# Six more weight buffers for the first 16 experts, and the feed-forward up tiles as one product of 512 columns and one of 256 per strip

**Profiler page.** How to read it: one execution, slowest core, us unless ns; L and a number is a source line. 1 busy time by engine, 2 the same in 40 slices (tenths; PEclk the granted TensorE clock), 3 DMA queues, 4 the chain that set the end, 5 groups by cost and what they waited for, 6 DMA issues and landing times. The chain is left out here.

```text
span 2959.4 us, 45725 instructions
## 1 busy us (share of the span) xinstructions
PE 2819.3 (95%) x18389; PEld 2056.7 (69%) x18389; DVE 1219.8 (41%) x1621; ACT 951.5 (32%) x1213; POOL 67.3 (2%) x130
## 2 busy tenths in 40 slices
PE   7989999999999999899999999999999999999998
PEld 5764444333343434399888988899899789989898
DVE  2553111111111111154584736545544864555544
ACT  2321111111111111154431645444543433463543
POOL 3010000000000000010000000100100000000000
PEclk9988999999999999999999999999999999999999
DMA  8586999999999999975443623555665345434552
GB/s 276 187 308 270 417 418 417 419 417 418 418 418 418 417 418 417 405 225 186 123 127 115 192 94 128 167 185 170 187 207 177 103 120 158 128 114 158 180 191 76
DMA packets 321680, 737.65 MB, mean 249 GB/s; under 512 B 14216, under 2 KB 234944, under 8 KB 283664
## 3 DMA queue, kind: packets, MB, share of 16 engines
q1 hardware_dynamic: 316784, 726.71, 66.9%
q0 software_dynamic: 4768, 9.12, 1.3%
HBM read 734.73 MB, written 1.05 MB: 249 GB/s over the span
## 5 line engine op out<-in xcount | busy, mean ns | idle before, releaser
L1475 PE MATMUL ps<-u_upper,w_lower 128*128 128x256 f32 x1984 | 523.8, 284 | 0.6 <-DVEq L2385 0.6
L465 PE MATMUL ps<-arena,ring 128*128 128x256 f32 x2304 | 510.9, 382 | 1.2 <-DVE arena L447 1.2
L465 PEld LDWEIGHTS ps<-arena,ring 128*128 128x128 f32 x2304 | 436.0, 191 | 62.6 <-issue 3.6
L1475 PE MATMUL ps<-u_upper,w_upper 128*128 128x256 f32 x1408 | 401.4, 285 | 3.4 <-DVE u_lower L1883 3.4
L1475 PE MATMUL ps<-u_lower,w_upper 128*128 128x256 f32 x1408 | 400.2, 284 | 0.0
L1877 DVE TENSOR_TENSOR w_lower<-ring,w_upper 128x2048 fp32r<-128x2048 f32 x128 | 293.3, 2292 | 216.2 <-ACT w_upper L1842 216.2
L1512 PE MATMUL ps<-arena 128*64 128x512 f32 x1632 | 366.2, 599 | 13.9 <-DMA arena<-in_exp_w_up 13.9
L1475 PEld LDWEIGHTS ps<-u_upper,w_lower 128*128 128x128 f32 x1984 | 368.8, 193 | 1.4 <-DVEq L2385 1.4
L1628 DVE TENSOR_SCALAR arena<-ps 128x512 f32<-128x512 f32 x34 | 23.5, 692 | 790.3 <-PE ps L1512 790.3
L1842 ACT ACTIVATE w_upper<-ring 128x2048 fp32r<-128x2048 f32 x128 | 244.8, 1913 | 196.4 <-PE ps L1475 196.4
L1512 PEld LDWEIGHTS ps<-arena 128*64 128x64 f32 x1632 | 110.2, 137 | 252.6 <-issue 198.6
(11 more groups left out here) (582 smaller groups left out, 3371.1 us busy)
## 6 DMA issues: line engine op xcount, KB each, us to landing
arena<-in_exp_w_up SPq DMA_DIRECT2D x204, 1024.0 KB, 20.3
ring<-in_exp_w_down SPq DMA_DIRECT2D x136, 1024.0 KB, 22.4
ring<-in_w_in SPq DMA_DIRECT2D x75, 1024.0 KB, 5.8
ring<-in_exp_w_up SPq DMA_DIRECT2D x68, 1024.0 KB, 24.1
ring<-in_ffn_w_gate SPq DMA_DIRECT2D x44, 1024.0 KB, 5.4
ring<-in_ffn_w_up SPq DMA_DIRECT2D x44, 1024.0 KB, 5.4
ring<-in_ffn_w_down SPq DMA_DIRECT2D x44, 1024.0 KB, 4.9
ring<-in_ada_w SPq DMA_DIRECT2D x24, 1024.0 KB, 10.5
```

The lines of the kernel that those rows point to most:

```text
L465: ins = nc.tensor.matmul(bank(b, 2, TOK)[:, m, :], w[:, k, m * P:(m + 1) * P], rhs[:, k, :], start=(k == 0 and (part is None or (part == 0 ...
L1475: ins = nc.tensor.matmul(out_, w_ if w_is_lhs else x_, x_ if w_is_lhs else w_, start=start and n == 0, stop=stop and n == 2, skip_group_ch ...
```

**Old kernel.**

| what | value |
|---|---|
| time of the profiled execution | 2961.03 us |
| its span | 2959.4 us |
| TensorE busy | 2819.3 us (95%) |
| VectorE busy | 1219.8 us (41%) |
| ScalarE busy | 951.5 us (32%) |
| DMA over the span | 737.65 MB, 249 GB/s |
| upper part of a weight tile, ScalarE (L1842) | 1913 ns, 128 times |
| lower part of a weight tile, VectorE (L1877) | 2292 ns, 128 times |
| three-pass products, up tiles (L1475, 256 columns) | 284 to 285 ns each |
| three-pass products, down tiles (L1475, 512 columns) | 389 to 391 ns each |

**Reference program.**

```python
def moe(h, router_w, router_b, w_up, b_up, w_down, b_down):
    logits = (xt @ router_w + router_b).astype(jnp.float32)
    top_vals, top_idx = lax.top_k(logits, TOP_K)
    gates = jax.nn.softmax(top_vals, axis=-1)
    ...
    # each expert: up (1024 -> 2 x 1024), clipped gate and linear halves, down (1024 -> 1024)

def swiglu(x, w_gate, w_up, w_down):
    return (jax.nn.silu(x @ w_gate) * (x @ w_up)) @ w_down

def second_block(x, ...):
    h = x
    for i in range(DEPTH_2):                       # DEPTH_2 is 2
        f = swiglu(rmsnorm(h, ffn1_pre_g[i]), ffn1_w_gate[i], ffn1_w_up[i], ffn1_w_down[i])
        h = h + 0.5 * rmsnorm(f, ffn1_post_g[i])
        ...                                        # the mixer
        f = swiglu(rmsnorm(h, ffn2_pre_g[i]), ffn2_w_gate[i], ffn2_w_up[i], ffn2_w_down[i])
        h = h + 0.5 * rmsnorm(f, ffn2_post_g[i])
    return h
```

**Modification.** For the first 16 experts there are six more buffers for up slices (`oslot`), in parts of the arena and in `ffn_buf` that the stage didn't use or that smaller tiles were moved out of. Even experts use the one set and odd experts the other; the order of requests is now the early slices of the next expert, then the late slices of this one. From expert 16 on there is one set as before. The loads of the experts' biases start earlier, and some small tiles and semaphores are merged.

In the feed-forwards the upper and lower part of the activation lie side by side, so that upper weights by both is one product of 512 columns into a whole PSUM bank; lower weights by upper activation is added to the left half. ScalarE copies the right half out, and VectorE adds it to the left. Gate tiles now always use banks 4 and 5, up tiles 6 and 7, and TensorE waits for the sum of the tile before in the same banks.

```diff
...
@@ -197,11 +197,18 @@
         EAT = 21440
         e_ready = [sem(f"e_ready{s}") for s in range(ESLOTS)]
         e_used = sem("e_used")
+        o_ready = [sem(f"o_ready{s}") for s in range(ESLOTS)]
 
         FREE_SLOTS = 4
+        PAIRS = 8
+        ONE_SET = 2 * PAIRS
 
         def eslot(k):
             return view(EAT + 2048 * k, 2048)
+
+        def oslot(k):
+
+            return ffn_buf[:] if k == 5 else view(8192 + 2048 * k, 2048)
 
         def skip_tile(sp, T, rnd):
             s = T % SLOTS
@@ -285,26 +292,49 @@
             up = a["exp_w_up"].rearrange("a e k n -> (a e) k n")
             dn = a["exp_w_down"].rearrange("a e k n -> (a e) k n")
 
-            def block_loads(b, e):
-                for k in range(KT):
-                    if k < ESLOTS:
-                        sp.wait_ge(e_used, b * ESLOTS + k + 1)
-                        sp.sem_inc(sem("slots_taken"), 1)
-                        sp.dma_start(eslot(k), up[e, k * P:(k + 1) * P, :]).then_inc(e_ready[k], 16)
+            def up_loads(count, e, odd):
+
+                for k in range(ESLOTS):
+                    if count is None:
+                        sp.wait_ge(w_used, (T_WOUT1 + 3) // SLOTS * SLOTS + SLOTS + (T_WOUT1 + 3) % SLOTS + 1)
+                        if k == 5:
+                            sp.wait_ge(sem("router_step"), 1)
                     else:
-                        load_slot(sp, T_MOE + k - ESLOTS, b, up[e, k * P:(k + 1) * P, :])
+                        sp.wait_ge(e_used, count + k + 1)
+                    sp.sem_inc(sem("slots_taken"), 1)
+                    dst, landed_at = (oslot(k), o_ready[k]) if odd else (eslot(k), e_ready[k])
+                    sp.dma_start(dst, up[e, k * P:(k + 1) * P, :]).then_inc(landed_at, 16)
+
+            def late_loads(b, e):
+
+                for k in range(ESLOTS, KT):
+                    load_slot(sp, T_MOE + k - ESLOTS, b, up[e, k * P:(k + 1) * P, :])
                 for c in range(4):
                     rows = dn[e].rearrange("(h c p) n -> c p h n", h=2, c=4)[c]
                     load_slot(sp, T_MOE + KT - ESLOTS + c, b, rows, D)
 
             sp.sem_inc(e_used, FREE_SLOTS)
-            with sp.Fori(0, NE) as b:
-                block_loads(b, b)
+            up_loads(0, 0, False)
+            late_loads(0, 0)
+            up_loads(None, 1, True)
+            with sp.Fori(0, PAIRS - 1) as i:
+                up_loads(i * (2 * ESLOTS) + ESLOTS, i * 2 + 2, False)
+                late_loads(i * 2 + 1, i * 2 + 1)
+                up_loads(i * (2 * ESLOTS) + 2 * ESLOTS, i * 2 + 3, True)
+                late_loads(i * 2 + 2, i * 2 + 2)
+            up_loads((ONE_SET - 1) * ESLOTS, ONE_SET, False)
+            late_loads(ONE_SET - 1, ONE_SET - 1)
+            late_loads(ONE_SET, ONE_SET)
+            with sp.Fori(ONE_SET + 1, NE) as b:
+                up_loads(b * ESLOTS, b, False)
+                late_loads(b, b)
             blocks = blocks_of(sp)
             sp.wait_ge(sem("blocks"), 2)
             with sp.If(blocks > NE):
                 with sp.Fori(NE, blocks) as b:
-                    block_loads(b, sp.value_load(itmp[0:1, bass.ds(b + (P + 4), 1)], min_val=0, max_val=NE - 1))
+                    e = sp.value_load(itmp[0:1, bass.ds(b + (P + 4), 1)], min_val=0, max_val=NE - 1)
+                    up_loads(b * ESLOTS, e, False)
+                    late_loads(b, e)
             if upto < 3:
                 return
             nl = LAYERS
...
@@ -1478,21 +1505,21 @@
 
 
         HALF = 512
-        xe = view(6144, KT, BT)
-        sel = view(6656, TT, BT)
-        sel_g = view(6784, TT, 2, BT)
-        scat = view(7040, TOK)
-        y_sb = view(7296, HALF)
-        hidden_t = view(7808, 4, 2, BT)
-        X_gate, X_sig, X_lin, X_out = (view(8320 + HALF * k, HALF) for k in range(4))
-        rank = view(10368, TT, NB + 2)
-        gate = view(10468, TT, NB + 2)
-        owner = view(10568, NB + 2)
-        halves = view(10624, P)
-        past = view(10752, OVER, NE)
-        part = view(11264, OVER, NE)
-        more = view(11776, 4, NE)
-        of = view(11904, 4, OVER)
+        X_gate, X_lin, X_sig = (view(HALF * k, HALF) for k in range(3))
+        hidden_t = view(2 * HALF, 4, 2, BT)
+        xe = view(3 * HALF, KT, BT)
+        rank = view(6144, TT, NB + 2)
+        gate = view(6244, TT, NB + 2)
+        owner = view(6344, NB + 2)
+        halves = view(6400, P)
+        past = view(6528, OVER, NE)
+        part = view(7040, OVER, NE)
+        more = view(7552, 4, NE)
+        of = view(7680, 4, OVER)
+        sel = view(7744, TT, BT)
...
@@ -1535,7 +1562,7 @@
             pe.wait_ge(sem("h_rows"), 2)
             pe.wait_ge(sem("sel_ready"), 1)
             pick()
-            with pe.Fori(0, blocks) as b:
+            def block(b, loads, odd):
                 pe.wait_ge(sem("picked_read"), b + 1)
                 pe.wait_ge(sem("bias_ready"), b + 1)
                 for g in range(2):
@@ -1543,8 +1570,8 @@
                                      skip_group_check=True)
                 for k in range(KT):
                     if k < ESLOTS:
-                        pe.wait_ge(e_ready[k], (b + 1) * 16)
-                        up_slice(eslot(k), k).then_inc(e_used, 1)
+                        pe.wait_ge(o_ready[k] if odd else e_ready[k], loads * 16)
+                        up_slice(oslot(k) if odd else eslot(k), k).then_inc(e_used, 1)
                     else:
                         T = T_MOE + k - ESLOTS
                         landed(pe, T, b)
...
@@ -1571,6 +1598,12 @@
                     T = T_MOE + KT - ESLOTS + c
                     landed(pe, T, b)
                     down_slice(wrows(T), c).then_inc(w_used, 1)
+
+            with pe.Fori(0, PAIRS) as i:
+                block(i * 2, i + 1, False)
+                block(i * 2 + 1, i + 1, True)
+            with pe.Fori(ONE_SET, blocks) as b:
+                block(b, b - (PAIRS - 1), False)
             pe.wait_ge(sem("y_copied"), blocks + 1)
             pe.wait_ge(sem("scat_ready"), blocks + 1)
             put_back(True).then_inc(sem("moe_out"), 1)
...
@@ -1632,7 +1666,7 @@
                 v.scalar_tensor_tensor(out=X_lin, in0=X_lin, scalar=1.0, in1=X_gate, op0=ALU.add, op1=ALU.mult)
                 dve.drain()
                 dve.wait_ge(sem("expert_sigmoid"), b + 1)
-                v.tensor_tensor(X_out, X_lin, X_sig, ALU.mult).then_inc(sem("expert_hidden"), 1)
+                v.tensor_tensor(X_lin, X_lin, X_sig, ALU.mult).then_inc(sem("expert_hidden"), 1)
                 choose_bias(bass.ds(b + 1, 1))
             return blocks - NE
 
...
@@ -1753,8 +1787,10 @@
         NT = 3 * NCH
         WH = [w_upper[:, 2048 * k:2048 * k + 2048] for k in range(3)]
         WL = [w_lower[:, 2048 * k:2048 * k + 2048] for k in range(3)]
-        UH, UL = view(0, KT, TOK, of=u_upper), view(0, KT, TOK, of=u_lower)
+        U2 = view(0, KT, 2, TOK, of=u_both)
+        UH, UL = U2[:, :, 0, :], U2[:, :, 1, :]
         HH, HL = (view(1024 * k, 2, 2, W, of=hidden_parts) for k in range(2))
+        rest = view(27712, 2, 2, W)
 
         def ffn_up_pe(pe, T, T0, rnd, b, strip=None):
 
@@ -1763,11 +1799,14 @@
             wh, wl = (w[k3].rearrange("p (k n) -> p k n", n=W) for w in (WH, WL))
             for m in range(2):
                 c = slice(m * P, m * P + P)
+                both = ps[:, b + m, :]
                 for k in range(KT):
                     if strip and m == 0:
                         strip(k)
-                    ins = passes_mm(bank(b, 2, TOK)[:, m, :], wh[:, k, c], wl[:, k, c], UH[:, k, :], UL[:, k, :],
-                                    True, k == 0, k == KT - 1, False)
+                    nc.tensor.matmul(both, wh[:, k, c], U2[:, k, :, :].rearrange("p a b -> p (a b)"), start=(k == 0),
+                                     stop=False, skip_group_check=True)
+                    ins = nc.tensor.matmul(both[:, 0:TOK], wl[:, k, c], UH[:, k, :], start=False, stop=(k == KT - 1),
+                                           skip_group_check=True)
             ins.then_inc(sem("tile_mm"), 1)
 
         def ffn_down_pe(pe, T, T0, rnd, count, par, last):
@@ -1810,16 +1849,17 @@
                 pe.wait_ge(sem("u_parts"), nf * KT + max(k + 1, 2))
 
             ffn_up_pe(pe, T0, T0, r, 4, strip)
-            ffn_up_pe(pe, T0 + 1, T0, r, 5)
+            ffn_up_pe(pe, T0 + 1, T0, r, 6)
 
             for b in range(4):
                 nc.tensor.matmul(ps[:, b, 0:1], ident[:], zero, start=True, stop=False, skip_group_check=True)
 
             def chunk(c, c4, rnd, last):
-                b = 4 + 2 * ((c4 + 1) % 2)
                 if not last:
-                    ffn_up_pe(pe, T0 + 2 + 3 * c4, T0, rnd, b)
-                    ffn_up_pe(pe, T0 + 3 + 3 * c4, T0, rnd, b + 1)
+                    pe.wait_ge(sem("ffn_sums"), nf * 2 * NCH + 2 * c + 1)
+                    ffn_up_pe(pe, T0 + 2 + 3 * c4, T0, rnd, 4)
+                    pe.wait_ge(sem("ffn_sums"), nf * 2 * NCH + 2 * c + 2)
```

(128 more changed lines are left out.)

**After the run.** The kernel now needs 0.69% less time.

The changed kernel takes 2941.82 us, the median of 4 runs (2940.12 to 2945.73), beside 2964.3 us for the kernel before: 22.5 us less, a ratio of 0.9931 with a 95% interval of 0.9918 to 0.9944. The profiled execution took 2940.96 us, its span is 2939.3 us (2959.4 before).

A forecast was written before the change was run, and what follows sets the result against it. The prediction took the expert stage to be bound by its weights' transfers at 418 GB/s and the feed-forwards by TensorE. Its terms summed as 2963.75 - 15 - 18 + 3 = 2934 us, range 2922 to 2952.

The forecast's parts named there:

- Six buffers give 15 us at the end of the expert stage: Expert stage: 6.29 MB land ahead of it while transfers stand still, 6.29 / 418 = 15 us less at its end.
- The gain shows only after expert 16, and the 18 blocks from there on are enough to collect it: Expert stage: the 15 us show only after expert 16; 18 other experts, each with 2.3 us spare TensorE time, collect them.
- A strip goes from 0.36 to 0.347 us, 18 us in all: Feed-forwards: merging products takes a strip to 0.227 + 0.12 = 0.347 us, a gain of 0.013; 1,408 strips give 18 us.
- Copies and sums stay off TensorE's path: Feed-forwards: two copies and two sums a chunk, near 0.7 us each, end several us before the product reusing their banks.
- 3 us lost at the last chunks: Each feed-forward's last chunk, where the chain ends on VectorE: about 0.7 us added, 3 us in all.

**Why the prediction was right in direction and too large in size.**

- **Six buffers give 15 us at the end of the expert stage: right, and the main cause of the outcome.** Weights of 12.58 MB an expert need 30.1 us at 418 GB/s, TensorE 27.8 us. The buffers moved 6.29 MB into a time in which the transfers had mostly stood still (208 instead of 85 GB/s from 200 to 250 us). The stage became 15.1 us shorter. With the six buffers kept but filled only once the first expert was running, the kernel took 2955.55 us instead of 2941.82, and the stage was 13.6 us longer: the head start carries the gain, not the depth. With the buffers alone, and the feed-forwards of the kernel before, the kernel took 2947.93 us against 2963.1 us for the kernel before. The Trainium skill, page "DMA: Bandwidth & Descriptors", section "Rules for kernel authors", advises to issue a transfer early and to wait on its semaphore late, so that the fixed setup cost overlaps; the trace agrees with the advice, with 13.6 us for it here, but what it saved is the time of 6.29 MB.
- **The gain shows only after expert 16, and the 18 blocks from there on are enough to collect it: right.** Block 16 began 1.4 us earlier than before. From there six blocks ran at 27.8 us each, 2.3 us less than the transfers allow, and one at 28.9 us, 6 x 2.3 + 1.2 = 15 us, and then the distance was 30.1 us again. While two sets alternate, the late slices of an expert (the last two up slices and the down slices) are behind the early ones (the first six up slices) of the next in the queue, so TensorE waits as long as before although more data lie ready: from 500 to 700 us it waited 13.0 us, for late slices alone, where it had waited 11.5 us for early and late ones.
- **A strip goes from 0.36 to 0.347 us, 18 us in all: the term that was mis-sized.** A strip is the products with one 128x128 block of a weight tile; there are 1,408 in the four feed-forwards. It came to 0.3527 us, a gain of 0.0073 and not 0.013 us: 1,408 x 0.0073 = 10 us. The forecast had added the distance of products of 512 columns in a row (0.227 us) and that of products of 256 in a row (0.12 us), and supposed that they keep these distances in alternation. With eight long and then eight short products a strip took 0.346 to 0.349 us. Without ScalarE's copies and VectorE's sums it stayed at 0.353 us in tiles that follow without a wait, so their traffic in PSUM is not the cause. The order of the lengths bears on it, but alternation alone isn't the cause either: the same alternating products ran at 0.346 us a strip in the gate and the up tile behind a wait of 0.8 us. What sets the pace is open.
- The price of one product, which the change saves, is 0.120 - 256 / 2.4 GHz = 13 ns by this trace, at a granted clock of 1.00. The Trainium skill, page "TensorE: Matmul & The Clock Gate", section "Wait — 56ns, not 53.3ns?", puts the fixed cost of a product behind another at about 2.5 ns; by that the strip would have gained 2.5 ns, an estimate of 3.5 us in all. The measured gain of 7.3 ns lies between, and the measurement decides. The section "Back-to-back issue gap" of the page "TensorE: Matmul & The Clock Gate" of the Trainium skill says that in a stream of weight loads and products the distance is set by both together; no run here separates the two.
- **Copies and sums stay off TensorE's path: right.** The view of TensorE's waits has no wait for ScalarE's copies of the right half or VectorE's sums, and a sum was done 4 us before its banks were used again.
- **3 us lost at the last chunks: right.** A chunk is a gate tile, an up tile and a down tile. TensorE's wait for the last down tile rose from 3.3 to 6.3 us over the four feed-forwards; without copies and sums it is 3.1 us.
- **Not foreseen:** the down tile behind the alternating stream takes 5.50 instead of 5.47 us, 0.035 x 36 = 1.3 us for nine chunks in each of the four feed-forwards. So the feed-forwards repeat a gain of about 10 - 1.3 - 3.0 = 6 us, where 15 us had been forecast. The profiled executions show 8.3 us. In the one of before the first two tiles of two feed-forwards ran at a granted clock of 0.84 (14.4 us for tiles that take 12.6 to 12.7 us at 1.00), in the one of after those of one at 0.88 (13.6 us instead of 12.4 to 12.5).

The sum of what was measured, 15 + 6 = 21 us, agrees with 22.5 us within the spread of the runs; the forecast of 30 us was too large by the one mis-sized term.

**What to carry to other kernels.**

In this kernel more buffers in a stage that is bound by transfers were worth the bytes that they let move ahead of it, divided by the rate: look for the stretch where the transfers stand still and whether the buffers are free there, and expect the gain only where the order of requests lets the other engine have it. When products are merged, don't rely on distances read from uniform streams: read or measure the mixed order in tiles that follow without a wait. The long products together and then the short ones may be worth a trial, but look at tiles where TensorE waits for its operands one by one: here they lost most of a microsecond by it.

**What the runs showed of the hardware.**

**Two paces of the same stream.** At a granted clock of 1.00 (the share of TensorE's full clock that it was given) the alternating products run at 0.346 to 0.347 us a strip in some tiles and at 0.351 to 0.354 us in others. In the changed kernel all tiles from the second chunk on have the slower pace; the gate and up tile of the first chunk have the faster one in three feed-forwards of four. In the kernel without copies and sums the gate and up tile of the fifth chunk, behind a wait of 0.8 us, have it in all four, and behind the next down tile the slower pace is back. Not every short wait does it: in the changed kernel's third feed-forward the first chunk ran at 0.353 us.

**A lower clock at a busy TensorE.** One mixer took 4.4 us longer in the profiled execution of after. TensorE in order of time and busy time by stage there, and the same stretch (257 us behind the end of the first feed-forward) before:

```profile
1686.04 4.18 PE L2362 MATMUL ps<-arena 128*128 128x32 f32 x32
1690.02 10.22 PE L495 MATMUL ps<-arena,ring 128*128 128x256 f32 x33
```

```profile
1690.00:1695.00 5.00, 5.00 (x13) 4.01 (x14) 0.72 (x4) 4.77 (x7) 0.00 (x0) 0.50 0.01 3
```

```profile
1710.00:1715.00 5.00, 5.00 (x25) 4.41 (x24) 0.45 (x2) 4.59 (x6) 0.00 (x0) 1.00 0.00 0
```

Behind 32 products of only 32 columns the granted clock is 0.50, that is 1.2 GHz of 2.4, and 13 products run in 5 us instead of 25, although the record has TensorE busy all the time. In the same place before, behind the same 32 products, it stayed at 1.00. With the six buffers filled late it was the other layer's mixer that took 4 us longer, with a granted clock of 0.56 from 2553 to 2558 us, again behind 32 such products; so the place moves from one execution to another. Over the 12 runs of the kernel before, the mean granted clock is 0.978 in the two longest (2967.82 and 2968.63 us) and 0.982 in the shortest (2958.81 us), so a lower clock somewhere is part of why single runs differ by some us. What makes it fall is open.
